# One layer of a three-mixer block on eight cores: start-up spins, order of the first splits, and place of the second query step

## The chip, the cores and the metric

The kernel runs on the 8 cores of one Trainium2 chip, four on each die. The time is the device time of the slowest core in microseconds (us). Each core has TensorE (PE; its weight loads are the row PEld), VectorE (DVE), ScalarE (ACT), GpSimd (POOL) and SyncE (SP), whose queue issues nearly all transfers.

## The reference

One layer over 512 tokens of 1024 features. The products that the change touches are the first of the layer:

```
h = rms_norm(x, norm_mix_w)
qa, ka, va, z, xbc, dt_raw, qs, ks, vs, gates = split_cols(h @ w_in)
oa = swa_sink_attention(qa, ka, va, sinks, rel_bias)
ob = ssd_mixer(z, xbc, dt_raw, ...)
oc = stick_breaking_attention(qs, ks, vs)
x = x + (sigmoid(g0)*(oa @ wo_a) + sigmoid(g1)*(ob @ wo_b) + sigmoid(g2)*(oc @ wo_c)) @ w_merge
x = x + square(relu(rms_norm(x, norm_ffn_w) @ w_ff1)) @ w_ff2
out = rms_norm(x, final_norm_w)
```

## The kernel before

Each core gives 64 tokens of the output and computes keys, values and the state-space inputs for the whole window of 512 tokens before them, four tiles of 128 tokens. No core waits for another. The weights come as pieces of 128x2048 float32 (1 MB), each read once, in the order in which `plan()` names them; SP issues their loads in that order and waits, where a buffer is not yet free, for the TensorE step that read it last.

`plan()` also writes out by hand one list of steps, STEPS. Every engine walks the same list in order and executes what of each step is its own. So an instruction stands in its engine's queue behind all that the list has before it.

Products over the whole window are made exact to about float32 by splitting: a weight w is held as w_hi (ACT copies it to the rounded type fp32r) and w_lo = w - w_hi (DVE subtracts), and x, times the norm's weight, as two such parts in `h_split`. Each block of 128 features then takes three matmuls: hi by hi, hi by lo, lo by hi.

The steps that matter here:

- `spin`: matmuls on constants, whose results nobody reads. 9 after POOL has made `ident` and `ones`, 2 more once the low part of the first x tile is there.
- `x_scale (t, part)`: x tile t times the norm's weight, into `hf` (DVE, L914; for tile 1, part 2, POOL, L680). Parts 0 and 1 have 2 of the 8 feature blocks, part 2 has 4.
- `x_make (t, part)`: ACT copies `hf` to the high part (L748), DVE subtracts to get the low part (L922).
- `split_half (n, half)`: the high and low parts of half a weight piece (ACT L738, DVE L908). The first half-piece is taken in two quarters.
- `v_part (v[t], part)`: the value product of token tile t (PE L1334): parts 0 and 1 have 6 matmuls of 128x512, part 2 has 12.
- `x_power`, `x_square`: squares of x (ACT L743) and their sums by feature block (DVE L928, L929).
- `own (qq, j)`: the query product of the own 64 tokens, in two steps of 16 matmuls (PE L1237), each reading two pieces.
- `x_sum`: PE sums the squares over features (L1294, L1296), DVE takes the mean (L933), POOL the power -0.5 (L687). POOL also copies the own tokens to `hown` here.
- `split k01_p`: both parts of the first key piece (ACT L732, DVE L901), read by the key tiles `k01[0]` and `k01[1]` (PE L1266). `drain v`: ACT scales a value tile by the result of `x_sum`. `rows`: PE turns the norm's factors into rows (L1302). `dt`: the product with the step-size weights (PE L1360).

Of the kernel before, what the change touches and what calls it, by code (L numbers as in the profile page):

```python
# [63 lines left out]
def plan():  # L64
# [11 lines left out]
    def tile(kind, i, used):  # L76
        tiles.append((kind, i, used))
        return len(tiles) - 1
# [36 lines left out]
    q_in = [(piece("w_in", 512 * j, 4, C_QS, 512, 4 * j), piece("w_in", 512 * j, 4, C_QA, 512, 4 * j)) for j in range(2)]  # L115
    qq = tile("qq", 0, [*q_in[0], *q_in[1]])
    k01_p, k01 = context("ks", C_KS, (0, 1))
    def rest(t):
        return [("x_scale", (t, 2)), ("x_make", (t, 2))]

    then(("x_scale", (0, 0)), ("x_make", (0, 0)), ("x_scale", (1, 0)), ("split_half", (0, 0)), ("x_scale", (2, 0)),
         ("x_make", (1, 0)), ("v_part", (v[0], 0)), ("x_scale", (3, 0)), ("x_make", (2, 0)), ("v_part", (v[1], 0)),
# [4 lines left out]
         *rest(1), ("x_power", 0), ("v_part", (v[0], 2)), *rest(2), ("x_power", 1), ("v_part", (v[1], 2)), *rest(3),  # L127
         ("x_square", 0), ("x_power", 2), ("x_power", 3), ("x_square", 1), ("v_part", (v[2], 2)), ("x_square", 2),
         ("x_square", 3), ("v_part", (v[3], 2)),
         ("own", (qq, 0)), ("x_sum", 0), ("split", k01_p), ("own", (qq, 1)), ("drain", v[0]), ("drain", v[1]), ("rows", 0),  # L130
         ("drain", v[2]), ("drain", v[3]), ("bias_rows", 0))
    k23_p, k23 = context("ks", C_KS + 256, (2, 3))
    z = pair("z", 0, "w_in", 0, C_Z)
    put(k01[0], ("dt", 0), first=[("drain", qq), ("split", k23_p)])
# [110 lines left out]
ON_POOL = (1, 2)  # L245
# [81 lines left out]
def build(nc, ins, out):  # L327
    with ExitStack() as ctx:
# [10 lines left out]
        def raw_home(b, a):  # L339
# [114 lines left out]
        constants, zeroed, gsum_made = sem("constants"), sem("zeroed"), sem("gsum_made")  # L454
# [4 lines left out]
        h_made, h_made_pool, h_hi, h_lo, own_copied = (  # L459
            sem(n) for n in ("h_made", "h_made_pool", "h_hi", "h_lo", "own_copied"))  # L460
# [44 lines left out]
        def made(part=None):  # L505

            if part == ON_POOL:
                return h_made_pool, 1
            parts = X_SCALED if part is None else X_SCALED[:X_SCALED.index(part) + 1]
            return h_made, sum(p != ON_POOL for p in parts)  # L510

# [125 lines left out]
        def _(g):  # L637
# [11 lines left out]
            own(g.memset(minus_half[:, :], -0.5))  # L649
            own(g.memset(ident[:, :], 0.0))  # L650
            sel(ident[:, :], ALU.not_equal, 1.0, 1, -1)
            g.memset(ones[:, :], 1.0).then_inc(constants, 1)
# [22 lines left out]
            for kind, k in STEPS:  # L675
                if kind == "x_scale" and k == ON_POOL:
                    t, part = k
                    g.wait_ge(cols_in, 16)
                    g.wait_ge(x_in[t][part], 16)
                    g.tensor_tensor(hf[:, t, X_PARTS[part], :], xin[t][:, X_PARTS[part], :], norm_weight(part),  # L680
                                    ALU.mult).then_inc(h_made_pool, 1)
                elif kind == "x_sum":
# [25 lines left out]
        def _(a):  # L708
# [15 lines left out]
            for kind, k in STEPS:  # L724
# [8 lines left out]
                elif kind == "split_half":  # L733
                    n, half = k
                    s, h = SLOTS[n][0], HI_SLOTS[n][0]
                    a.wait_ge(*((weights_in[s], 16) if half else (half_in[n], 16)))
                    for c0, c1, signal in two_parts(n, half):
                        a.activation(w_hi[h][:, c0:c1], raw[s][:, c0:c1],  # L738
                                     ACT.Copy).then_inc(first_hi if signal else weights_hi, 1)
                elif kind == "x_power":  # L740
                    a.wait_ge(*made((k, 2)))
                    a.wait_ge(*made((k, 1)))
                    a.activation(xin[k][:, :, :], xin[k][:, :, :], ACT.Square).then_inc(x_squares, 1)  # L743
                elif kind == "x_make":
                    t, part = k
                    feats = X_PARTS[part]
                    a.wait_ge(*made(k))
# [119 lines left out]
        def _(v):  # L867
# [27 lines left out]
            for kind, k in STEPS:  # L895
# [14 lines left out]
                elif kind == "x_scale":  # L910
                    t, part = k
                    if k != ON_POOL:
                        v.wait_ge(x_in[t][part], 16)
                        v.tensor_tensor(hf[:, t, X_PARTS[part], :], xin[t][:, X_PARTS[part], :], norm_weight(part),  # L914
                                        ALU.mult).then_inc(h_made, 1)
                elif kind == "x_make":
                    t, part = k
                    feats = X_PARTS[part]
                    if k == ON_POOL:
                        v.wait_ge(h_made_pool, 1)  # L920
# [710 lines left out]
```

## Time and profile before

| | us |
|---|---|
| median of 3 runs | 272.16 (271.83 to 272.18) |
| the profiled execution | 273.03 |
| span of its slowest core, core 1, first to last instruction | 271.3 |
| spans of the eight cores | 268.0 to 271.3 |
| PE busy on core 1 | 261.2 (96%) |
| DVE, ACT, POOL busy | 124.7, 81.4, 15.4 |
| bytes moved by the core's DMA engines | 82.00 MB, 302 GB/s on average |

The time exceeds the span of the slowest core by 1.73 us, which lies outside the recorded instructions. The rows further down are from this one execution; those without a core named are of core 1. A matmul's end is modelled in the profile, so distances are taken from start to start. In a timeline row the bracket gives how long the engine had been idle before it, and what ended that.

### The profile page before, as it was taken

To read this page: it belongs to the slowest core of one execution; us is meant where nothing else is said; L and a number is where in the kernel's file an instruction comes from. 1 tells how busy PE (TensorE), PEld (TensorE's weight loads), DVE (VectorE), ACT (ScalarE), POOL (GpSimd) and SP (SyncE) were. 2 spreads that over 40 slices of the span, in tenths; PEclk is the share of its full clock that TensorE was granted. 3 is DMA by queue.
4 is the path that set the end of the run, shared out by engine and by line. 5 is a ranking of instruction groups with operands and counts; after the bars stand their busy time and mean duration, and the time that the engine had idled before them with its cause. 6 is when DMAs were issued, how large, how long until landed. Compare 5 with 4: busy or idle time off the path is not lost.

```text
span 271.3 us, 3715 instructions; the slowest of 8 cores (268.0 to 271.3 us)
## 1 busy us (share of the span) xinstructions
PE 261.2 (96%) x1487; PEld 159.2 (59%) x1487; DVE 124.7 (46%) x225; ACT 81.4 (30%) x124; POOL 15.4 (6%) x35
## 2 busy tenths in 40 slices
PE   7799999999999999999999999999999999999991
PEld 6588747656647748548768787744763333333451
DVE  1697534246715784546967686358431110101012
ACT  2576039004609466534152422121000020000001
POOL 2020038000000020000000000000100000000000
PEclk9799999999999999999999999999999999999998
DMA  6999983999999999999999945999999999999941
GB/s 142 300 338 330 335 291 113 279 298 338 335 341 341 345 374 307 318 333 351 327 349 350 353 170 215 266 330 310 318 339 358 322 353 339 351 332 344 332 182 39
DMA packets 14756, 82.00 MB, mean 302 GB/s; under 512 B 1642, under 2 KB 3474, under 8 KB 6036
## 3 DMA queue, kind: packets, MB, share of 16 engines
q1 hardware_dynamic: 14516, 81.57, 90.3%
q8 instruction: 12, 0.20, 0.3%
q10 hardware_dynamic: 224, 0.20, 0.2%
q14 instruction: 4, 0.03, 0.1%
HBM read 81.49 MB, written 0.27 MB: 301 GB/s over the span
## 4 chain that ended last, share of the span: by engine, by line
PE 61%; issue 29%; DVE 3%; DMA 3%; ACT 1%; POOL 0%; POOLq 0%; SPq 0%; ACTq 0%; DVEq 0%
PE pj L1266 29%; PE pj L1237 10%; PE pj L1334 5%; PE mx L1334 4%; PE mx L1237 3%; DMA raw<-weights 3%; PE mx L1476 2%; PE mx L1484 1%; PE pj L1277 1%; DVE w_lo L901 1%; DVE xsT L880 1%; PE mx L1409 1%; PE mx L1422 1%; PE mx L1435 1%; PE mx L1360 1%
## 5 line engine op out<-in xcount | busy, mean ns | idle before, releaser
L1266 PE MATMUL pj<-h_split,w_hi 128*128 128x512 f32 x224 | 70.8, 397 | 0.0
L1266 PEld LDWEIGHTS pj<-h_split,w_hi 128*128 128x128 f32 x224 | 40.9, 188 | 11.6 <-issue 3.6
L1266 PE MATMUL pj<-h_split,w_lo 128*128 128x512 f32 x112 | 43.8, 391 | 0.0
L1237 PE MATMUL pj<-raw,hown 128*64 128x512 f32 x128 | 29.6, 599 | 0.0
L901 DVE TENSOR_TENSOR w_lo<-raw,w_hi 128x1024 fp32r<-128x1024 f32 x18 | 21.3, 1227 | 17.1 <-ACT w_hi L732 17.1
L1237 PE MATMUL pj<-raw,h2T 128*64 128x512 f32 x128 | 28.4, 594 | 0.0
L880 DVE SCALAR_TENSOR_TENSOR xsT<-tok,cols,xsT 128x509 f32<-128x509 f32 (+2 forms) x30 | 22.5, 750 | 10.2 <-ACT xsT L718 9.5
L1266 PEld LDWEIGHTS pj<-h_split,w_lo 128*128 128x128 f32 x112 | 21.0, 188 | 4.6
L732 ACT ACTIVATE w_hi<-raw 128x1024 fp32r<-128x1024 f32 x18 | 18.0, 1052 | 14.0 <-DMA raw<-weights 14.0
L1237 PE MATMUL mx<-raw,fT 128*64 128x512 f32 x96 | 22.0, 596 | 0.0
L1237 PEld LDWEIGHTS pj<-raw,h2T 128*64 128x64 f32 x128 | 9.0, 137 | 17.0 <-issue 16.9
L987 DVE TENSOR_SCALAR fr<-pj 128x512 f32<-128x512 f32 x4 | 2.8, 692 | 34.0 <-PE pj L1237 34.0
L851 ACT ACTIVATE fT<-mx 128x512 f32<-128x512 f32 x4 | 2.4, 598 | 48.9 <-PE mx L1525 48.9
L1237 PEld LDWEIGHTS pj<-raw,hown 128*64 128x64 f32 x128 | 8.3, 136 | 14.7 <-issue 14.4
L718 ACT ACTIVATE xsT<-tok,cols 128x512 f32<-128x512 f32 x10 | 8.1, 815 | 26.1 <-DVE tok L982 26.1
L1237 PEld LDWEIGHTS mx<-raw,fT 128*64 128x64 f32 x96 | 6.5, 137 | 11.9 <-issue 11.9
L1334 PE MATMUL pj<-w_hi,h_split 128*128 128x512 f32 x32 | 9.8, 429 | 2.0 <-ACT w_hi L738 2.0
L982 DVE TENSOR_TENSOR tok<-pj,rrow 128x512 f32<-128x512 f32 x10 | 6.9, 690 | 10.5 <-PE pj L1266 10.4
L816 ACT ACTIVATE xsT<-xsT 128x512 f32<-128x512 f32 x8 | 5.1, 632 | 19.1 <-DVE xsT L880 19.1
L1334 PEld LDWEIGHTS pj<-w_hi,h_split 128*128 128x128 f32 x32 | 6.4, 204 | 3.9 <-issue 2.2
L1334 PE MATMUL mx<-w_hi,h_split 128*128 128x512 f32 x32 | 8.6, 390 | 0.0
L914 DVE TENSOR_TENSOR hf<-xin,cols 128x256 f32<-128x256 f32 (+1 forms) x11 | 5.3, 491 | 6.0 <-DMA xin<-x_window 3.1
(245 smaller groups left out, 309.9 us busy)
## 6 DMA issues: line engine op xcount, KB each, us to landing
raw<-weights SPq DMA_DIRECT2D x72, 1024.0 KB, 15.3
raw<-weights SPq DMA_DIRECT2D x6, 512.0 KB, 8.4
xin<-x_window SPq DMA_DIRECT2D x8, 128.0 KB, 7.0
xin<-x_window SPq DMA_DIRECT2D x4, 256.0 KB, 8.7
trev<-rel_rows SPq DMA_DIRECT2D x2, 128.0 KB, 13.4
x_own<-x_own SPq DMA_DIRECT2D x2, 128.0 KB, 13.9
wdt<-w_dt SPq DMA_DIRECT2D x1, 128.0 KB, 15.5
out<-yout SPq DMA_DIRECT2D x1, 128.0 KB, 2.5
```

The source lines that it names most:

```text
L718: a.activation(dst, src, ACT.Identity, scale=vec[:, col:col + 1], bias=vec[:, V_CB + ct:V_CB + ct + 1]).then_inc(signal, 1)
L732: a.activation(w_hi[h][:, cols], raw[s][:, cols], ACT.Copy).then_inc(weights_hi, 1)
L816: a.activation(dst, xsT[k % 2][:, :], ACT.Silu).then_inc(conv_silu, 1)
L880: m = v.scalar_tensor_tensor(out=dst[:, d0 - t0:t1 - t0], in0=src[:, d0 - sh:t1 - sh], scalar=vec[:, col:col + 1], in1=dst[:, d0 - t0:t1 - ...
L901: v.tensor_tensor(w_lo[s][:, c], raw[s][:, c], w_hi[HI_SLOTS[k][0]][:, c].bitcast(F32), ALU.subtract).then_inc(lo_vec, 1)
L914: v.tensor_tensor(hf[:, t, X_PARTS[part], :], xin[t][:, X_PARTS[part], :], norm_weight(part), ALU.mult).then_inc(h_made, 1)
L982: v.tensor_tensor(tok[:, :], BANKS[b], rrow[:, :], ALU.mult).then_inc(bank_read[b], 1)
L987: v.tensor_scalar(fr[i % 2][:, :], BANKS[b], 0.0, None, ALU.max).then_inc(bank_read[b], 1)
L1237: m = pe.matmul(dst[OWN * h:OWN * h + OWN, first:first + cols.stop - cols.start], tokens(PIECES[n][5] + kk), w, start=opens and kk == 0, s ...
L1266: m = pe.matmul(dst, w[:, kk, :], h_rows(h, kk), start=kk == 0 and x == 0, stop=kk == KT - 1 and x == 2)
L1334: m = pe.matmul(BANKS[BANK[c]], h_rows(h, 4 * q + kk)[:, P * t:P * t + P], w[:, kk, :], start=part == 0 and x == 0 and kk == 0, stop=q == ...
L1476: m = pe.transpose(mx[:, 4 + k % 2, P * j:P * j + P], xsT[k % 2][:, P * j:P * j + P], ident[:, :])
```

## The change

The spins start as soon as POOL has filled `ones`, which is now its first constant; there are 20 of them, with `ones` as both operands, and none waits for x. In the list of steps the first half-piece's split stands ahead of the second x tile's multiply, and every multiply on DVE is followed more closely by its own split. ACT makes the high part of the part-0 tiles straight from x by a scaled copy, two instructions of 128x128 in place of one of 128x256, without waiting for DVE's multiply. The multiply that POOL did is now on DVE. `x_sum` comes ahead of `own (qq, 0)`; `own (qq, 1)` comes after the key tile `k01[0]` and `dt`. The key piece is fifth in the order of pieces, where it was seventh; the second two query pieces follow it.

```diff
     v = [tile("v", t, vs) for t in range(TT)]
-    q_in = [(piece("w_in", 512 * j, 4, C_QS, 512, 4 * j), piece("w_in", 512 * j, 4, C_QA, 512, 4 * j)) for j in range(2)]
-    qq = tile("qq", 0, [*q_in[0], *q_in[1]])
+    def queries(j):
+        return [piece("w_in", 512 * j, 4, C_QS, 512, 4 * j), piece("w_in", 512 * j, 4, C_QA, 512, 4 * j)]
+
+    q_first = queries(0)
     k01_p, k01 = context("ks", C_KS, (0, 1))
-    def rest(t):
-        return [("x_scale", (t, 2)), ("x_make", (t, 2))]
-
-    then(("x_scale", (0, 0)), ("x_make", (0, 0)), ("x_scale", (1, 0)), ("split_half", (0, 0)), ("x_scale", (2, 0)),
-         ("x_make", (1, 0)), ("v_part", (v[0], 0)), ("x_scale", (3, 0)), ("x_make", (2, 0)), ("v_part", (v[1], 0)),
+    qq = tile("qq", 0, q_first + queries(1))
+
+    then(("x_scale", (0, 0)), ("x_make", (0, 0)), ("split_half", (0, 0)), ("x_scale", (1, 0)), ("x_make", (1, 0)),
+         ("v_part", (v[0], 0)), ("x_scale", (2, 0)), ("x_make", (2, 0)), ("v_part", (v[1], 0)), ("x_scale", (3, 0)),
          ("x_make", (3, 0)), ("v_part", (v[2], 0)), ("x_scale", (0, 1)), ("split_half", (0, 1)), ("v_part", (v[3], 0)),
...
          ("x_scale", (0, 2)), ("split_half", (1, 0)), ("x_make", (0, 2)), ("v_part", (v[3], 1)), ("split_half", (1, 1)),
-         *rest(1), ("x_power", 0), ("v_part", (v[0], 2)), *rest(2), ("x_power", 1), ("v_part", (v[1], 2)), *rest(3),
+         ("x_scale", (1, 2)), ("x_scale", (2, 2)), ("x_make", (1, 2)), ("x_power", 0), ("v_part", (v[0], 2)),
+         ("x_scale", (3, 2)), ("x_make", (2, 2)), ("x_power", 1), ("v_part", (v[1], 2)), ("x_make", (3, 2)),
          ("x_square", 0), ("x_power", 2), ("x_power", 3), ("x_square", 1), ("v_part", (v[2], 2)), ("x_square", 2),
-         ("x_square", 3), ("v_part", (v[3], 2)),
-         ("own", (qq, 0)), ("x_sum", 0), ("split", k01_p), ("own", (qq, 1)), ("drain", v[0]), ("drain", v[1]), ("rows", 0),
-         ("drain", v[2]), ("drain", v[3]), ("bias_rows", 0))
+         ("x_square", 3), ("v_part", (v[3], 2)), ("x_sum", 0), ("own", (qq, 0)), ("split", k01_p), ("drain", v[0]),
+         ("drain", v[1]), ("rows", 0), ("drain", v[2]), ("drain", v[3]), ("bias_rows", 0))
     k23_p, k23 = context("ks", C_KS + 256, (2, 3))
     z = pair("z", 0, "w_in", 0, C_Z)
-    put(k01[0], ("dt", 0), first=[("drain", qq), ("split", k23_p)])
+    put(k01[0], ("dt", 0), first=[("split", k23_p)])
+    own(qq, 1)
+    drain(qq)
     kava_p = piece("w_in", 0, KT, C_KA, 256)
...
 HALVED = (0, 1, len(PIECES) - 1)
-ON_POOL = (1, 2)
 X_PARTS = [slice(0, 2), slice(2, 4), slice(4, 8)]
...
-            if part == ON_POOL:
-                return h_made_pool, 1
-            parts = X_SCALED if part is None else X_SCALED[:X_SCALED.index(part) + 1]
-            return h_made, sum(p != ON_POOL for p in parts)
+            return h_made, len(X_SCALED) if part is None else X_SCALED.index(part) + 1
...
-            own(g.memset(minus_half[:, :], -0.5))
+            g.memset(ones[:, :], 1.0).then_inc(ones_made, 1)
             own(g.memset(ident[:, :], 0.0))
             sel(ident[:, :], ALU.not_equal, 1.0, 1, -1)
-            g.memset(ones[:, :], 1.0).then_inc(constants, 1)
+            g.memset(minus_half[:, :], -0.5).then_inc(constants, 1)
             own(g.memset(tri[:, :], 1.0))
...
             for kind, k in STEPS:
-                if kind == "x_scale" and k == ON_POOL:
-                    t, part = k
-                    g.wait_ge(cols_in, 16)
-                    g.wait_ge(x_in[t][part], 16)
-                    g.tensor_tensor(hf[:, t, X_PARTS[part], :], xin[t][:, X_PARTS[part], :], norm_weight(part),
-                                    ALU.mult).then_inc(h_made_pool, 1)
-                elif kind == "x_sum":
+                if kind == "x_sum":
                     g.wait_ge(*made())
...
                     s, h = SLOTS[n][0], HI_SLOTS[n][0]
-                    a.wait_ge(*((weights_in[s], 16) if half else (half_in[n], 16)))
                     for c0, c1, signal in two_parts(n, half):
+                        a.wait_ge(*((weights_in[s], 16) if half else (half_in[n], 16)))
                         a.activation(w_hi[h][:, c0:c1], raw[s][:, c0:c1],
...
                     a.wait_ge(*made((k, 2)))
-                    a.wait_ge(*made((k, 1)))
                     a.activation(xin[k][:, :, :], xin[k][:, :, :], ACT.Square).then_inc(x_squares, 1)
...
                     feats = X_PARTS[part]
+                    if part == 0:
+                        a.wait_ge(cols_in, 16)
+                        a.wait_ge(x_in[t][part], 16)
+                        for kk in range(feats.start, feats.stop):
+                            m = a.activation(h_rows(0, kk)[:, P * t:P * t + P], xin[t][:, kk, :], ACT.Copy,
+                                             scale=vec[:, V_MIX + kk:V_MIX + kk + 1])
+                        m.then_inc(h_hi, 1)
+                        continue
                     a.wait_ge(*made(k))
...
                     t, part = k
-                    if k != ON_POOL:
-                        v.wait_ge(x_in[t][part], 16)
-                        v.tensor_tensor(hf[:, t, X_PARTS[part], :], xin[t][:, X_PARTS[part], :], norm_weight(part),
-                                        ALU.mult).then_inc(h_made, 1)
+                    v.wait_ge(x_in[t][part], 16)
+                    v.tensor_tensor(hf[:, t, X_PARTS[part], :], xin[t][:, X_PARTS[part], :], norm_weight(part),
+                                    ALU.mult).then_inc(h_made, 1)
                 elif kind == "x_make":
...
                     feats = X_PARTS[part]
-                    if k == ON_POOL:
-                        v.wait_ge(h_made_pool, 1)
                     v.wait_ge(h_hi, X_MADE.index(k) + 1)
+                    if part == 0:
+                        v.wait_ge(*made(k))
                     v.tensor_tensor(h_part(1, t, feats), feature_pairs(hf[:, t, feats, :]),
...
                 for _ in range(n):
-                    pe.matmul(mx[:, 5, 0:P], ones[:, :], ident[:, :], start=True, stop=True)
-
+                    pe.matmul(mx[:, 5, 0:P], ones[:, :], ones[:, :], start=True, stop=True)
+
+            pe.wait_ge(ones_made, 1)
+            spin(20)
             pe.wait_ge(constants, 1)
-            spin(9)
-            pe.wait_ge(h_lo, 1)
-            spin(2)
             for kind, k in STEPS:
...
                     pe.wait_ge(*made())
-                    pe.wait_ge(h_made_pool, 1)
                     for kk in range(KT):
```

## Rows read from the trace of the kernel before

**Rows 1.** Spans and granted clock of all cores

```profile
core 1: 271.3 us, clock 0.990
core 3: 268.0 us, clock 0.999
core 4: 270.0 us, clock 0.995
core 7: 270.9 us, clock 0.990
```

**Rows 2.** Waits of PE, the longest after the first weights: total us, times, longest

```profile
PE mx L1538 <- ACT y_sq L857: 0.8, 1, 0.8
```

**Rows 3.** Timeline of PE: start us, us, instruction, tiles, count

```profile
2.01 4.89 PE L1284 MATMUL mx<-ident,ones 128*128 128x128 f32 x22 [2.01 <-POOL ones L652]
8.90 1.53 PE L1334 MATMUL pj<-w_hi,h_split 128*128 128x512 f32 x4 [2.00 <-ACT w_hi L738]
...
11.08 1.91 PE L1334 MATMUL pj<-w_hi,h_split 128*128 128x512 f32 x4
...
13.55 1.09 PE L1334 MATMUL mx<-w_hi,h_split 128*128 128x512 f32 x4
...
14.93 1.07 PE L1334 MATMUL mx<-w_hi,h_split 128*128 128x512 f32 x4
```

**Rows 4.** Windows: us, PE busy (records), granted clock, DMA share, GB/s

```profile
10.00:11.00 1.00, 1.00 (x4) 0.50 0.89 301
```

**Rows 5.** Timeline of ACT and DVE around the first weights

```profile
8.13 1.15 ACT L738 ACTIVATE w_hi<-raw 128x512 fp32r<-128x512 f32 x2 [3.23 <-DMA raw<-weights]
8.50 0.42 DVE L914 TENSOR_TENSOR hf<-xin,cols 128x256 f32<-128x256 f32 x1 [3.14 <-DMA xin<-x_window]
...
8.84 1.28 DVE L908 TENSOR_TENSOR w_lo<-raw,w_hi 128x512 fp32r<-128x512 f32 x2
...
10.38 0.42 DVE L922 TENSOR_TENSOR h_split<-hf,h_split 128x256 fp32r<-128x256 f32 x1
```

**Rows 6.** Timeline of core 4 over the same stretch

```profile
7.08 1.15 ACT L738 ACTIVATE w_hi<-raw 128x512 fp32r<-128x512 f32 x2 [2.42 <-DMA raw<-weights]
...
8.61 1.29 DVE L908 TENSOR_TENSOR w_lo<-raw,w_hi 128x512 fp32r<-128x512 f32 x2
...
10.63 1.20 PE L1334 MATMUL pj<-w_hi,h_split 128*128 128x512 f32 x4 [0.17 <-DVE h_split L922]
...
12.12 1.09 PE L1334 MATMUL mx<-w_hi,h_split 128*128 128x512 f32 x4
```

**Rows 7.** Timeline: the last sums of squares and the PE steps after the values

```profile
30.80 0.29 DVE L929 TENSOR_TENSOR sums<-xin 128x128 f32<-128x128 f32 x1
...
32.70 3.65 PE L1237 MATMUL mx<-raw,hown 128*64 128x512 f32 x16
...
36.28 1.05 PE L1294 MATMUL mx<-ones,sums 128*128 128x1 f32 x8
```

**Rows 8.** Timeline of core 4: its last sum of squares

```profile
30.99 0.29 DVE L929 TENSOR_TENSOR sums<-xin 128x128 f32<-128x128 f32 x1
```

**Rows 9.** Timeline: the multiply on POOL and the DVE rows beside and after it

```profile
17.51 1.75 POOL L680 TENSOR_TENSOR hf<-xin,cols 128x512 f32<-128x512 f32 x1 [15.05 <-DMA xin<-x_window]
...
18.28 1.53 DVE L922 TENSOR_TENSOR h_split<-hf,h_split 128x512 fp32r<-128x512 f32 x1
...
20.87 0.68 DVE L922 TENSOR_TENSOR h_split<-hf,h_split 128x512 fp32r<-128x512 f32 x1
```

**Rows 10.** Timeline: the key piece's split, the means' power, rows, the first key tile

```profile
35.19 2.00 ACT L732 ACTIVATE w_hi<-raw 128x1024 fp32r<-128x1024 f32 x2 [8.48 <-DMA raw<-weights]
...
37.84 2.10 POOL L687 TENSOR_TENSOR stat<-stat,minus_half 128x5 f32<-128x5 f32 x1 [13.02 <-DVE stat L933]
...
40.97 0.65 PE L1302 MATMUL mx<-ident,stat 128*128 128x128 f32 x4
...
41.96 0.73 PE L1266 MATMUL pj<-h_split,w_hi 128*128 128x512 f32 x2
```

More of the change, by code:

```diff
@@ L452, in build @@
         bank_read = {b: sem("bank_read%d" % b) for b in range(5)}
-        constants, zeroed, gsum_made = sem("constants"), sem("zeroed"), sem("gsum_made")
+        ones_made, constants, zeroed, gsum_made = sem("ones_made"), sem("constants"), sem("zeroed"), sem("gsum_made")
         stat_cleared = sem("stat_cleared")
@@ L458, in build @@
         rows_spread, rows_made = sem("rows_spread"), sem("rows_made")
-        h_made, h_made_pool, h_hi, h_lo, own_copied = (
-            sem(n) for n in ("h_made", "h_made_pool", "h_hi", "h_lo", "own_copied"))
+        h_made, h_hi, h_lo, own_copied = (sem(n) for n in ("h_made", "h_hi", "h_lo", "own_copied"))
         ka_copied, ka_turned, kd_ready, c_turned, c_tap, c_read, c_silu = (
```

## The prediction

> **What bounds the kernel now.** I read the waits of TensorE first. Two are long: 2.01 us until POOL has its constants and 2.00 us until the first split weights [rows 3]. The longest that follows is 0.8 us near the end [rows 2]. So from the first value product to the end TensorE works without a gap, and the time of a core is the moment when that work gets going plus a constant. I checked the constant on two cores. The third value tile starts at 13.55 on core 1 and at 12.12 on core 4; their spans are 271.3 and 270.0 [rows 1, 3, 6]. That leaves 257.75 and 257.9. The eight spans differ by 3.3 us at most, and all of that arises before the third tile.
>
> Next I read what happens in those first 13.5 us. On core 1 the weights land late: ACT begins their high part at 8.13, after 3.23 us without work, and TensorE begins at 8.90 after 2.00 us idle [rows 3, 5]. About a microsecond later the granted clock is 0.50, the 1.2 GHz level [rows 4]; the third tile runs at full speed again. The second tile's six matmuls run inside that stretch and take 13.55 - 11.08 = 2.47 us. The third tile's six run at 2.4 GHz and take 14.93 - 13.55 = 1.38 us [rows 3]. Core 7, with span 270.9, has the same mean clock of 0.990; core 4, 270.0, and core 3, 268.0, have more [rows 1]. So the cores that set the time are those with late weights that also lose the clock.
>
> On core 4 the clock holds and something else costs. Its w_hi is begun at 7.08, so the first quarter is there 0.6 us later, but DVE starts the low part at 8.61, because the multiply of the second x tile stands ahead of it and waits for its transfer. The second tile therefore starts at 10.63, and the third 1.49 later [rows 6].
>
> The profiled execution took 273.03, its span 271.3, so 1.73 lies around it. The median of the runs shown is 0.87 under it. I make the sum on the profiled execution and then carry it over.
>
> **The change, part by part.**
>
> *Spins.* `ones` is now POOL's first constant. The wait for POOL that ended at 2.01 [rows 3] should end near 1.1, since three instructions ahead of it go. The 22 records of 11 spins took 4.89 us, 0.22 each, with the low level for most of it [rows 3]. Twenty spins are 40 records: 8.9 us if all are low, 4.4 if all ran at twice the pace. They end between 5.5 and 10.0. Some will be high, as they were before, so I take 8.0 to 9.0. On core 1 that closes all but about half a microsecond of the 2.00 us gap and leaves the start at 8.90. If they end at 10.0, the first value tile starts 1.1 later there, but it then runs at 1.38, so the second starts at 11.4 in place of 11.0: 0.4 us for the upper bound. On a core whose weights are there by 6.7 the spins are in the way for 1.3 to 2.3 us, and for 3.3 at worst. Such a core has about 3 us to spare (core 3, rows 1), so this costs nothing unless the upper bound holds.
>
> *The order of the first splits.* On core 1 DVE can begin the low part when the first quarter of w_hi is there, 8.84 as now [rows 5]. Behind it stand the multiply and the low part of the second x tile: 8.84 + 1.28 + 0.42 + 0.42 = 10.96. Now that low part is begun at 10.38 and ends at 10.80, so the new order is 0.16 later here: the multiply that filled an idle moment at 8.50 [rows 5] goes behind the split. The second tile starts at 10.96 instead of 11.08, the third at 10.96 + 1.38 = 12.34 instead of 13.55. **The gain on core 1 is 1.2 us, and nearly all of it is the clock.** On core 4 the same chain is 7.08 + 0.6 + 1.29 + 0.84 = 9.8, so the second tile could start 0.8 earlier than 10.63 [rows 6], and the third at 11.2, or at 11.8 if the spins end at 9.0.
>
> A page weighs the same price. By the Trainium skill, page "TensorE: Matmul & The Clock Gate", section "Wait — 56ns, not 53.3ns?", a 512-column matmul starts every 426.7 ns cold and every 215.7 ns warm. Six of them would then lose 1.27 us where the rows give 2.47 - 1.38 = 1.09, and the sum for core 1 would be 0.2 us larger. I use the rows.
>
> *ACT's scaled copies.* No row has a 128x128 one. The nearest row from above is the split's quarter, 128x512 in 0.6 us [rows 5]; the floor is nothing. Two of them cost between 0 and 1.2 us per tile in place of one 128x256 copy; that copy is of the order of DVE's 0.42 for that shape. I take 0.6 for the pair, a size nearer the copy it replaces. They run on ACT while DVE is busy with the 1.28 us split, so the first pair is hidden. If the pair took 1.2, it would end on core 1 at 9.28 + 1.2 = 10.5, level with DVE's multiply. Without that cover it would cost 0.2.
>
> *POOL's multiply to DVE.* It adds 0.68 us to DVE, the time of a 128x512 row. But while POOL multiplied for 1.75 us, a DVE subtraction took 1.53 where the same form takes 0.68 otherwise [rows 9]. So DVE gives 0.68 and gets 0.85 back, which I count as nothing. If the stretch does not come back, the squares end 0.7 later. What that meets is the next item.
>
> *`x_sum` ahead of the first query step.* This is the only place where a wait loses its cover. `x_sum` needs the last sum of squares. That is ready at 31.09 on core 1 and at 31.28 on core 4 [rows 7, 8]. TensorE finishes the values at 32.70, and today a query step of 36.28 - 32.70 = 3.58 stands between [rows 7]. Behind the waiting `x_sum` stands everything TensorE has. From the third tile to the end of the values it is 32.70 - 13.55 = 19.15 us. So core 1 arrives at 12.34 + 19.15 = 31.5, and the sums, at 31.1 to 31.3, are just there. Core 4 arrives at 11.2 + 19.15 = 30.35, or 30.95 behind late spins, and waits until 31.3 or 31.4. Its gain is thus eaten. From the end of the values to the end of the span it is 271.3 - 32.70 = 238.6 us, so core 4 ends at 31.4 + 238.6 = 270.0, as before. Core 1 ends at 31.5 + 238.6 = 270.1.
>
> *The key tile between the query steps.* The same instructions in another order on TensorE. Its weights: the key piece now lands at or before 35.19, where ACT was waiting for it [rows 10], and two pieces move behind it; at the 301 GB/s of the window [rows 4] 2 MB are 7 us, so it comes near 28. ACT takes 2.0. DVE, behind the mean of `x_sum`, begins no later than POOL's power did, 37.84 - 36.28 = 1.56 after the start of `x_sum` [rows 7, 10], and takes twice the 1.28 of half a piece [rows 5]: done near 35.6. Between 32.70 and the key tile at 41.96 lie two query steps and 9.26 - 7.16 = 2.1 us of small products; with one query step fewer the tile starts at 31.5 + 2.1 + 3.58 = 37.2. That is 1.6 us of cover, so nothing. POOL's power takes 2.10 and was over at 39.94 while `rows` ran at 40.97 [rows 10]; behind the query step it still has 3.58 - 2.10 less about 0.4 of handing over: 1.1 us of cover, as now. The second query step needs its pieces some 10 us later than their landing. On SP the wait for the bias row comes free over 4 us earlier, as the key tile does, and pieces 10 to 13 go out sooner; two later pieces take buffers freed by `dt` instead of by the query step, which is 4 us later than now, behind 4 MB still in flight. TensorE waits for no transfer either way.
>
> **The sum.** Core 1 falls by 1.2 to 270.1, core 4 stays at 270.0, core 7 (270.9, same clock as core 1) falls by about as much to 269.8. The slowest is 270.1, and with the 1.73 the same execution would read 271.8 in place of 273.0. The median, 0.87 under the profile, has a deciding core near 270.4. If all of that difference is earlier weights, the gain there is again 1.2. If it is that core 4's kind of core decides, the floor of 270.0 allows 0.4 or 0.5. I take 0.95, nearer the first, since earlier weights come with earlier x tiles, which move the sums and so the floor. **Forecast: 271.2 us**, own range 270.6 to 271.6.
>
> **The rivals.** A change of 0.2%, 0.54 us, is about what a measurement of this kernel tells from none.
>
> *The gain stops at the sums of squares* (18%). Cores that kept their clock decide the unprofiled runs, and they now wait at `x_sum`. For it: core 4's last sum at 31.28 equals its arrival before, 12.12 + 19.15 = 31.27. Against it: with four times 1.4 us of additions behind the last x tile, it moves with the transfers. Time: 272.16 less 0.4, 271.8.
>
> *The clock is lost all the same* (7%). Core 1 has half a microsecond idle before 8.90 and 10.96 - 8.90 - 1.38 = 0.7 before the second tile, 1.2 us against 2.0 before. If the level still falls in this stretch, the 1.1 us go again and only 0.1 is won: 272.0. The Trainium skill, page "TensorE: Matmul & The Clock Gate", section "What's actually happening", says that the count of matmuls at the lower level differs from run to run of one kernel. By that, single executions would show this even if the median does not.
>
> *Slower: `x_sum` waits* (13%). One mechanism: the chain multiply, high part, low part, squares on DVE and ACT ends late. Each microsecond beyond 31.5 on any core is a microsecond of the kernel, where 3.58 us were free. From 33.2 on it decides: 33.2 + 238.6 + 1.73 - 0.87 = 272.7. That needs 1.9 us more than core 4's 31.28. The multiply without its refund is 0.7, four longer pairs on ACT up to 2.4. Against it: both would have to stand in the chain in full. Time: about 272.9.
>
> *More than the forecast* (5%). The floor of the sums moves too, and all cores meet at spins ending near 8.0: 8.0 + 2.8 + 19.15 + 238.6 + 0.86 = 269.4 at the very least; I put 270.4.
>
> **How the numbers follow.** The forecast has 57%. Faster by more than 0.2% is under 271.62: forecast and the larger gain, 0.62. Within it: the first two rivals, 0.25. Slower, above 272.70: 0.13. The range from 270.3 to 272.6 leaves out the slower case and the far end of the larger gain.
>
> **What would show it.** In the profile after: spins from about 1.1, ending 8.0 to 9.0; granted clock 1.00 on every core from the first value tile; DVE's first w_lo right behind the first w_hi; the third tile at 12.3 on the latest core; TensorE reaching `x_sum` within 0.3 of the last sum, with a short wait there on early cores; spans of the eight cores closer together, 269.5 to 270.1; no wait ahead of the first key tile. I am wrong if the slowest core had kept its clock before, if the wait at `x_sum` is over 1 us, or if TensorE waits for a piece between 36 and 60 us.

## The result, and the profile after

The kernel after took 271.33 us (median of 19 runs), beside 272.20 for the kernel before in the same comparison (19 runs). The ratio is 0.9964, 95% interval 0.9954 to 0.9974: faster by 0.36%. The profiled execution took 271.55, its span is 269.8, and 1.75 lies around it. Executions in which the cores of one die ran at a much lower mean granted clock than the others (one of the 19 of after, at 308.41, and two of the 35 of before beside the first four experiments) are left out of ratios and counts, and during eight of the twelve experiments below the cores of every execution, of the kernel before too, had mean clocks of 0.91 to 0.98 (in one experiment down to 0.82), so of these eight only stretches of the traces are used in which the same matmuls last as long as elsewhere.

The spans and clocks of the eight cores, to be held against [rows 1]:

```profile
core 0: 269.0 us, clock 0.997
core 1: 269.8 us, clock 0.997
core 2: 268.7 us, clock 0.994
core 3: 269.1 us, clock 0.997
core 4: 268.7 us, clock 0.993
core 5: 267.9 us, clock 0.998
core 6: 268.3 us, clock 0.995
core 7: 269.5 us, clock 0.993
```

The slowest core went from 271.3 to 269.8, and the distance between the cores from 3.3 to 1.9 us. The start-up of TensorE on core 1, against [rows 3]:

```profile
1.06 6.87 PE L1282 MATMUL mx<-ones 128*128 128x128 f32 x40 [1.06 <-POOL ones L647]
8.30 1.40 PE L1331 MATMUL pj<-w_hi,h_split 128*128 128x512 f32 x4 [0.37 <-ACT w_hi L730]
...
10.40 1.21 PE L1331 MATMUL pj<-w_hi,h_split 128*128 128x512 f32 x4 [0.24 <-DVE h_split L920]
```

And the timeline of core 7, whose third tile is the latest of the eight:

```profile
8.51 1.38 PE L1331 MATMUL pj<-w_hi,h_split 128*128 128x512 f32 x4 [0.31 <-ACT w_hi L730]
9.72 0.63 PE L1331 MATMUL pj<-w_lo,h_split 128*128 128x512 f32 x2
10.61 1.18 PE L1331 MATMUL pj<-w_hi,h_split 128*128 128x512 f32 x4 [0.25 <-DVE h_split L920]
```

The spins last until the weights are nearly there: 2.00 us idle ahead of the first value tile on core 1 became 0.37. Four matmuls of the second tile take 1.21 where they took 1.91, and in this trace no value matmul on any core runs at the lower level. (On core 1 the first weights also came earlier than in the trace of before: ACT begins them at 7.52, there at 8.13.) The granted clock in the window that stood at 0.50 [rows 4] (columns as there; between PE and clock: PEld, DVE, ACT, POOL):

```profile
10.00:11.00 1.00, 0.76 (x4) 0.51 (x4) 0.90 (x3) 1.00 (x3) 0.00 (x0) 1.00 0.81 247
```

At the other end of the start-up the sums of squares, which `x_sum` reads. First core 1, then core 2, where TensorE waits (PEld is its weight load):

```profile
30.05 0.29 DVE L927 TENSOR_TENSOR sums<-xin 128x128 f32<-128x128 f32 x1
...
30.97 0.95 PE L1291 MATMUL mx<-ones,sums 128*128 128x1 f32 x8
31.85 0.28 PE L1293 MATMUL mx<-ones,sums 128*64 128x1 f32 x4
31.99 3.63 PE L1235 MATMUL mx<-raw,hown 128*64 128x512 f32 x16
```

```profile
29.84 0.29 DVE L927 TENSOR_TENSOR sums<-xin 128x128 f32<-128x128 f32 x1
30.18 0.97 PEld L1291 LDWEIGHTS mx<-ones,sums 128*128 128x128 f32 x8 [0.45 <-DVE sums L927]
```

Cores 2, 3 and 5 wait there, 0.36 to 0.45 us; none of them decides. One wait is new, near the end of core 1:

```profile
260.02 3.67 PE L1253 MATMUL mx<-raw,fT 128*64 128x256 f32 x32 [0.36 <-DMA raw<-weights]
```

### The profile page after: what moved, and what is told of

Same layout as the page of the kernel before. It is cut to its first block, busy times and chain, and to the rows that moved or that the text cites. A ratio compares the mean times of both kernels' runs of the same rounds, so it can differ in the third digit from the quotient of the medians.

```text
span 269.8 us, 3756 instructions; the slowest of 8 cores (267.9 to 269.8 us)
## 1 busy us (share of the span) xinstructions
PE 261.7 (97%) x1505; PEld 160.6 (60%) x1505; DVE 125.0 (46%) x226; ACT 82.2 (30%) x128; POOL 13.5 (5%) x34
## 4 chain that ended last, share of the span: by engine, by line
PE 61%; issue 29%; DVE 4%; DMA 2%; ACT 1%; POOL 0%; POOLq 0%; SPq 0%; ACTq 0%; DVEq 0%
PE pj L1264 29%; PE pj L1235 10%; PE mx L1331 4%; PE pj L1331 4%; PE mx L1235 3%; DMA raw<-weights 2%; PE mx L1472 2%; PE mx L1480 1%; PE pj L1275 1%; DVE w_lo L900 1%; DVE xsT L879 1%; PE mx L1405 1%; PE mx L1418 1%; PE mx L1431 1%; PE mx L1356 1%
## 5 line engine op out<-in xcount | busy, mean ns | idle before, releaser
L974 DVE TENSOR_TENSOR ks<-pj,rrow 128x512 f32<-128x512 f32 x4 | 2.8, 691 | 15.8 <-PE pj L1264 15.8
L1331 PE MATMUL pj<-w_hi,h_split 128*128 128x512 f32 x32 | 9.0, 400 | 0.6 <-ACT w_hi L730 0.4
L1282 PE MATMUL mx<-ones 128*128 128x128 f32 x40 | 6.9, 353 | 1.1 <-POOL ones L647 1.1
```

What stands on the lines that cost most here:

```text
L974: v.tensor_tensor(ks[:, i, :], BANKS[b], rrow[:, :], ALU.mult).then_inc(bank_read[b], 1)
L1282: pe.matmul(mx[:, 5, 0:P], ones[:, :], ones[:, :], start=True, stop=True)
L1331: m = pe.matmul(BANKS[BANK[c]], h_rows(h, 4 * q + kk)[:, P * t:P * t + P], w[:, kk, :], start=part == 0 and x == 0 and kk == 0, stop=q == ...
```

## The experiments

The first four ran side by side, 12 times each; the kernel before took 272.46 there. The row "after" is from the comparison above, with its own runs of before. Beside each ratio I give what all core-runs (runs times 8 cores) show. "Low" is a mean granted clock of 0.991 or less, as on cores 1 and 7 in [rows 1].

| kernel | us | ratio to before, 95% | low core-runs | slowest span, median |
|---|---|---|---|---|
| before (33 runs, beside the four below) | | | 38 of 264 | 270.6 |
| after (18 runs) | 271.33 | 0.9964 (0.9954 to 0.9974) | 0 of 144 | 269.6 |
| spins alone | 271.7 | 0.9973 (0.9961 to 0.9984) | 0 of 96 | 269.9 |
| first splits alone | 272.52 | 1.0005 (0.999 to 1.002) | 19 of 96 | 270.8 |
| spins and splits | 271.5 | 0.9969 (0.9954 to 0.9984) | 0 of 96 | 269.8 |
| all but the spins | 272.1 | 0.9986 (0.9974 to 0.9999) | 13 of 96 | 270.4 |

In the kernel before, the low core-runs have a median span of 270.6, the others 268.9; 24 of the 33 runs contain a low core, and in 22 of these a low core is the slowest.

**Spins alone.** The kernel before with the new start-up matmuls and nothing else.

```diff
-            own(g.memset(minus_half[:, :], -0.5))
+            g.memset(ones[:, :], 1.0).then_inc(ones_made, 1)
...
-            g.memset(ones[:, :], 1.0).then_inc(constants, 1)
+            g.memset(minus_half[:, :], -0.5).then_inc(constants, 1)
...
-                    pe.matmul(mx[:, 5, 0:P], ones[:, :], ident[:, :], start=True, stop=True)
+                    pe.matmul(mx[:, 5, 0:P], ones[:, :], ones[:, :], start=True, stop=True)
...
+            pe.wait_ge(ones_made, 1)
+            spin(20)
             pe.wait_ge(constants, 1)
-            spin(9)
-            pe.wait_ge(h_lo, 1)
-            spin(2)
```

> The kernel before with the new spins alone (20, from the first constant on). Theory 1, the clock makes the gain: about 0.9 us faster, ratio 0.9966, and no core under a mean clock of 0.992 in any run; the second value tile still starts late, behind the low parts. Theory 2, the order of the splits makes the gain: ratio 0.999 to 1.000, since the late cores lose at the multiply ahead of the split.

Measured: 0.9973, no low core. By the medians the spins alone give three quarters of the gain (0.27 of 0.36%); the two intervals overlap.

**The first splits alone.** Spins as before; of the list of steps only the first three lines are new, with ACT's scaled copies.

```diff
-    then(("x_scale", (0, 0)), ("x_make", (0, 0)), ("x_scale", (1, 0)), ("split_half", (0, 0)), ("x_scale", (2, 0)),
+    then(("x_scale", (0, 0)), ("x_make", (0, 0)), ("split_half", (0, 0)), ("x_scale", (1, 0)),
...
+                    if part == 0:
+                        a.wait_ge(cols_in, 16)
```

> The kernel before with the new order of the first splits and ACT's scaled copies alone; spins, POOL's multiply and query steps as before. Theory 1: some cores still fall to a mean clock of 0.990 and set the time, ratio 0.999 to 1.000. Theory 2: ratio 0.9966.

Measured: 1.0005, no gain. 19 of 96 core-runs are low, where before has 38 of 264. Cores 3 and 6 of its trace show a second form of the loss, and they are its slowest cores (270.2 and 270.1). Core 6:

```profile
2.02 5.06 PE L1294 MATMUL mx<-ident,ones 128*128 128x128 f32 x22 [2.02 <-POOL ones L652]
7.64 2.08 PE L1344 MATMUL pj<-w_hi,h_split 128*128 128x512 f32 x4 [0.56 <-ACT w_hi L738]
9.52 1.05 PE L1344 MATMUL pj<-w_lo,h_split 128*128 128x512 f32 x2
10.37 1.62 PE L1344 MATMUL pj<-w_hi,h_split 128*128 128x512 f32 x4
```

TensorE was idle for 0.56 us only. Its matmuls are at the low level from the first spin to beyond 10.37: the spins start 0.21 us apart up to the last one, where on core 1 of the same trace they go to 0.11 from 5.1 us on, and four value matmuls take 2.08 where core 1 of after has 1.40. Here the level had not risen yet, and the first tile pays. This form does not show in the mean granted clock, which is 0.995 on both cores, so the counts of low core-runs miss it. For it there are only the traces: the three with 11 spins (24 cores) have two cores whose whole first tile is at the low level in this way and four whose granted clock fell to 0.50; the nine with 20 spins (72 cores, those further down included) have none of either, and on each of these cores the pace of the spins doubles before they end, at 4.0 to 7.4 us.

**Spins and splits.** The two edits above together.

> The kernel before with both: new spins, new order of the splits; POOL's multiply and the query steps as before. If the two make the whole gain, the ratio is that of the full change, 0.9964. If the early x_sum costs time on cores whose sums are late, it is lower than that, by up to 0.4 us (0.9950).

Measured: 0.9969. On top of the spins the splits add 0.04%, which is nothing that can be told.

**All but the spins.** The kernel after with the 11 old spins.

```diff
                 for _ in range(n):
-                    pe.matmul(mx[:, 5, 0:P], ones[:, :], ones[:, :], start=True, stop=True)
+                    pe.matmul(mx[:, 5, 0:P], ones[:, :], ident[:, :], start=True, stop=True)
...
             pe.wait_ge(ones_made, 1)
-            spin(20)
             pe.wait_ge(constants, 1)
+            spin(9)
+            pe.wait_ge(h_lo, 1)
+            spin(2)
```

> The full change with the spins of before (9 after the constants, 2 behind the first low part of x). Theory 1: cores with late weights lose the clock again, mean clock near 0.990 on them, ratio 0.999 to 1.000. Theory 2: ratio stays near 0.9964.

Measured: 0.9986; the low cores are back, 13 of 96, and in 8 of the 12 runs one of them is the slowest. In its trace cores 3 and 7, the two slowest (270.5 and 270.3), lose the clock. Core 7 idles 2.22 us:

```profile
8.35 2.07 PE L1333 MATMUL pj<-w_hi,h_split 128*128 128x512 f32 x4 [2.22 <-ACT w_hi L730]
```

Cores 3 and 5 idled almost equally long, core 3 1.60 and core 5 1.63 us. Core 3 fell to 0.50 in the window from 10 to 11, core 5 held 1.00. Core 3, and behind it core 5:

```profile
10.00:11.00 1.00, 1.00 (x4) 0.60 (x3) 0.90 (x3) 0.35 (x2) 0.00 (x0) 0.50 0.97 306
```

```profile
10.00:11.00 1.00, 0.76 (x4) 0.32 (x3) 0.90 (x3) 0.77 (x3) 0.00 (x0) 1.00 1.01 303
```

So the length of the idle time alone does not decide it.

**Fourteen spins.** The kernel after with `spin(14)`. It ran twice, the first time beside the two kernels that follow.

```diff
-            spin(20)
+            spin(14)
```

> The full change with 14 spins instead of 20, ending some 1.5 to 2.5 us sooner, near 5.5 to 6.5. If the spins only have to bridge the wait for the weights, late cores are again 2 us without work, some fall to a mean clock of 0.990 and the ratio is 0.998 to 1.000. If an early start alone were enough, ratio 0.9964.

> The kernel after with 14 spins in place of 20. They end near 6.0 to 7.4 us; where the first weights land late, TensorE is idle for 1.0 to 2.1 us before the first value tile. Theory (the gain is the cover of that idle time, which keeps the clock): cores with late weights show a mean clock of 0.991 or less again, in some tenths of the core-runs as in the kernel with the old spins (13 of 96), with spans near 270.4, and the slowest is near 270.4: ratio 0.998 to 1.000. Rival (an early start of the spins is enough, their number does not matter): no core at 0.991 or less, slowest span 269.6 to 269.8, ratio 0.996 to 0.998.

The totals decide nothing (289.73 beside 289.99 for the kernel before, and 287.05 beside 287.54, where the runs of before spread from 283 to 290). The start-up can be read in the traces, since the lowered granted clock of this series begins later than 17 us there. In the first, core 3 idles 2.11 us and its first tile runs low; in the second, core 5 does so after 2.71:

```profile
9.16 2.08 PE L1331 MATMUL pj<-w_hi,h_split 128*128 128x512 f32 x4 [2.71 <-ACT w_hi L730]
11.04 1.05 PE L1331 MATMUL pj<-w_lo,h_split 128*128 128x512 f32 x2
```

Core 7 of the first trace idles 1.62 us, cores 3 and 6 of the second 1.57 and 1.71, and they keep the level (1.39 and 1.40 for four on the latter two). An early start is thus not enough: where the spins end two microseconds before the weights, the clock can still fall. How much time it costs over many runs was not measured.

**The old place of the query steps.** The kernel after with `x_sum` behind the first query step, the second query step ahead of the key tile, and the key piece seventh in the order of pieces again. It also ran twice.

```diff
-    q_first = queries(0)
+    qq = tile("qq", 0, queries(0) + queries(1))
     k01_p, k01 = context("ks", C_KS, (0, 1))
-    qq = tile("qq", 0, q_first + queries(1))
...
-         ("x_square", 3), ("v_part", (v[3], 2)), ("x_sum", 0), ("own", (qq, 0)), ("split", k01_p), ("drain", v[0]),
+         ("x_square", 3), ("v_part", (v[3], 2)), ("own", (qq, 0)), ("x_sum", 0), ("split", k01_p), ("own", (qq, 1)), ("drain", v[0]),
...
-    put(k01[0], ("dt", 0), first=[("split", k23_p)])
-    own(qq, 1)
-    drain(qq)
+    put(k01[0], ("dt", 0), first=[("drain", qq), ("split", k23_p)])
```

> The full change with the piece order and the query, key and x_sum steps of before. Theory 1, these moves are worth nothing: within 0.1 us of the full change, ratio near 0.9964. Theory 2, x_sum ahead of the query step costs a wait on some cores: this kernel is the faster by 0.2 to 0.4 us, 0.9955.

> The kernel after with one part undone: a query step stands between the value products and the sum of the squares again, and the second query step ahead of the first key tile. Theory (the gain is the clock, the query steps give nothing): no wait of TensorE on the sums, on rows or on the key tile over 0.3 us; the two waits of 0.36 and 0.45 us on cores 2 and 3 go, but those cores do not decide. Slowest span 269.6 to 269.8 as after, ratio to before 0.996 to 0.998, as the kernel after. Rival (the place of the query steps holds part of the gain): at least 0.4 us slower than the kernel after, ratio 0.998 to 1.000. Second rival (the waits at the sums decide in most runs of after): 0.3 us faster than after, ratio 0.9945 to 0.996.

The totals can't be compared (289.93 beside 289.99, and 287.6 beside 287.54). The trace says what the place is worth. Core 1 of the second run:

```profile
28.78 0.61 PE L1328 MATMUL mx<-w_lo,h_split 128*128 128x512 f32 x2
...
32.91 1.05 PE L1288 MATMUL mx<-ones,sums 128*128 128x1 f32 x8
...
46.11 0.74 PE L1261 MATMUL pj<-h_split,w_hi 128*128 128x512 f32 x2
```

The row at 28.78 is the last of the values, that at 46.11 the second key tile: 17.33 us for the sum, two query steps, the first key tile and `dt`. In the kernel after, core 7, the same work goes from 30.66 to 47.80, 17.14 us:

```profile
30.66 0.62 PE L1331 MATMUL mx<-w_lo,h_split 128*128 128x512 f32 x2
31.12 0.95 PE L1291 MATMUL mx<-ones,sums 128*128 128x1 f32 x8
...
47.80 0.73 PE L1264 MATMUL pj<-h_split,w_hi 128*128 128x512 f32 x2
```

The new order is 0.19 us shorter where TensorE does not wait for the sums (core 0 of both traces gives 17.33 and 17.14 too), and about 0.2 longer where it waits 0.4. The second figure is the difference of the two, not a measurement.

**The sum behind the query step, the rest as after.** Only `x_sum` and `own (qq, 0)` change places.

```diff
-         ("x_square", 3), ("v_part", (v[3], 2)), ("x_sum", 0), ("own", (qq, 0)), ("split", k01_p), ("drain", v[0]),
+         ("x_square", 3), ("v_part", (v[3], 2)), ("own", (qq, 0)), ("x_sum", 0), ("split", k01_p), ("drain", v[0]),
```

> The full change with x_sum behind the first query step, all else as in it. On cores whose last sum was late, the wait of 0.36 to 0.45 us at x_sum is gone. If such a core sets the time, 0.1 to 0.4 us faster; if late first weights do, no difference. POOL's power then has no query step behind it and the step rows comes straight after: up to 2 us slower.

Every core now waits 2.45 us for POOL's power ahead of `rows`, more than the 2 us expected. The total (295.53 beside 289.99) is not used. On core 0:

```profile
35.51 2.10 POOL L679 TENSOR_TENSOR stat<-stat,minus_half 128x5 f32<-128x5 f32 x1 [12.84 <-DVE stat L931]
```

```profile
37.66 1.06 PE L1299 MATMUL mx<-ident,stat 128*128 128x128 f32 x4 [2.45 <-POOL stat L679]
```

So a query step has to stand between `x_sum` and `rows`: moving `x_sum` ahead is what pays for moving the second query step away. The four small matmuls after that wait take 1.06 instead of 0.65, because the wait also costs the clock. The window behind it on core 0 (columns: PE, granted clock, DMA share, GB/s):

```profile
38.00:40.00 2.00, 2.00 (x8) 0.50 0.42 176
```

The granted clock falls to 0.50 on all eight cores, at 37.1 to 40.6 us, and on none in the traces of after and of the old query steps that ran beside this one. On core 0 the distance from the first key tile to `dt` is 8.08 us (39.39 to 47.47) where after has 5.67 (36.19 to 41.86), so the wait costs about as much again behind it.

**The multiply back on POOL.** The kernel after with `x_scale (1, 2)` on POOL again.

```diff
+                if kind == "x_scale" and k == ON_POOL:
...
+                    g.tensor_tensor(hf[:, t, X_PARTS[part], :], xin[t][:, X_PARTS[part], :], norm_weight(part),
+                                    ALU.mult).then_inc(h_made_pool, 1)
```

> The kernel after with only the multiply of part 2 of the second x tile back on POOL. Theory (neutral for the time, since TensorE does not wait there; the sums of squares move): POOL's multiply takes 1.7 to 1.8 us and stretches one or two DVE instructions beside it from 0.68 to 1.5; the last sum of squares comes 0.0 to 0.5 us later than in the kernel after, up to two more cores wait 0.3 to 0.8 us at the sum; the slowest span changes by less than 0.2 us, ratio 0.996 to 0.998. Rival (taking the multiply from POOL is what made the sums a microsecond earlier than forecast, and so carries part of the gain): last sums 0.7 to 1.0 us later, waits of 1.0 us or more at the sum on several cores, slowest span 270.2 or more, ratio 0.998 or more.

Neither came: the last sums are not later. DVE's chain from the low part of `split_half (1, 0)` to the last sum of squares takes at least 12.51 us with POOL's help, 13.15 in after, and 13.65 in before and in the kernel with the first splits alone. So the new order of the later steps shortens it by 1.1, and the multiply on DVE takes 0.6 of that back. On the eight cores the last sum started at 28.40 to 30.25, beside 28.70 to 30.26 in after, and no core waited at `x_sum`. The multiply itself took 1.04 to 2.06 us and lay beside a DVE instruction on every core. On six cores that was the low part of a half-piece, which took 1.82 to 2.06 where it takes 1.22 alone. On core 4 it was DVE's multiply, which took 1.53 where it takes 0.68:

```profile
18.60 2.06 POOL L683 TENSOR_TENSOR hf<-xin,cols 128x512 f32<-128x512 f32 x1 [16.25 <-DMA xin<-x_window]
19.68 1.53 DVE L925 TENSOR_TENSOR hf<-xin,cols 128x512 f32<-128x512 f32 x1
```

With the multiply on POOL the chain takes 12.51 to 12.64 on six cores, 13.05 on core 1 and 13.69 on core 4, against at least 13.15 in after. So it is 0.5 to 0.6 us shorter on most cores, although DVE is held up beside POOL's multiply, and 0.5 longer where the two multiplies meet. That no core waited at `x_sum` counts for cores 0 to 3 only: on cores 4 to 7 a lowered granted clock held TensorE back, and it came there at 31.2 to 33.3. What the place of the multiply does to the kernel's time was not settled (287.09 beside 287.54).

**The first half-piece as two quarters.** A candidate beyond the change: the first load is issued in two, and ACT begins on the first quarter.

```diff
+                if (n, half) == (0, 0):
+                    q = HALF // 2
+                    sy.dma_start(raw[s][:, 0:q], half_of(0, 0)[:, 0:q]).then_inc(first_in, 16)
+                    sy.dma_start(raw[s][:, q:HALF], half_of(0, 0)[:, q:HALF]).then_inc(half_in[0], 16)
+                    return
```

> The kernel after with the load of the first half-piece issued as two quarters, so that ACT can begin on the first quarter while the second is in flight. Theory (a core's time is the start of its third value tile plus a constant): ACT begins 0.5 to 0.8 us earlier, the spins, which end at 7.3 to 8.4, take half of it back; first value tile 0.2 to 0.6 earlier on the latest core, slowest span 269.2 to 269.5, ratio 0.9945 to 0.996. Rival (the transfers in flight share the same rate, so the first quarter lands with the half, or one more issue on SP delays the x tiles by as much): no change or up to 0.3 us later, ratio 0.996 to 0.998.

The first quarter is there early, the second is not. ACT on core 7:

```profile
4.49 0.63 ACT L736 ACTIVATE w_hi<-raw 128x512 fp32r<-128x512 f32 x1
...
7.46 0.63 ACT L736 ACTIVATE w_hi<-raw 128x512 fp32r<-128x512 f32 x1 [2.34 <-DMA raw<-weights]
```

The second quarter's copy starts at 5.71 to 7.82 on the seven cores that wait for it; in after the copy of the whole half starts at 5.29 to 7.73. Cores 5 and 7 run one value matmul and idle again, 0.67 and 0.55 us. The latest third tile is at 11.59, 0.5 earlier than 12.08; but on core 0 the last sum comes at 31.23 and TensorE waits there until 31.57, later than any `x_sum` of after. No gain was shown (287.53 beside 287.54, undecided).

**The kernel after once more,** beside the first runs of the old query steps, the fourteen spins and the sum behind the query step.

> The full change unaltered, beside the others on this chip: 0.9964 within 0.001.

It took 289.74 beside 289.99 for the kernel before, a ratio of 0.999 where 0.9964 was expected. The gain was not seen in this series, and for want of comparable totals that neither confirms nor refutes it. None of the variants was shown to beat the kernel after.

## Why the prediction was right, and where it was off

Forecast 271.2 us, measured 271.33: faster, by about what was forecast. Its main step is shown. Part of the closeness is luck. The sum gave 271.8 for the profiled execution, which took 271.55, and the 0.95 that carries it to the median was a choice between 1.2 and about 0.45. Core 1's weights came 0.6 us earlier in the profiled execution of after, and a late wait of 0.36 that I had not foreseen took back part of it. The eight spans were to lie between 269.5 and 270.1 and lie between 267.9 and 269.8: the sum gave cores 1, 4 and 7 too late (270.1, 270.0 and 269.8, measured 269.8, 268.7 and 269.5).

- *A core's time is the start of its third tile plus a constant.* Held within some tenths: 257.57 to 257.88 on the eight cores of before, 257.35 to 257.97 in after. The wider spread in after comes from the waits at `x_sum` and at the last piece. Third tile at 12.08 at the latest (forecast 12.3), before 13.55.
- *The gain is the clock, through the spins.* Shown from both sides: the spins alone give 0.27%, the change without them 0.14%, and the low cores are gone exactly in the kernels that have them. The rival that the clock is lost all the same is refuted: 0 of 144. But I saw only half of the mechanism. I blamed the idle time; the experiment with the splits alone shows that the level can also rise too late. An early start and more spins cover both, the second by the traces alone. How much of the gain belongs to each form was not measured.
- *The page's price for it.* By the Trainium skill, page "TensorE: Matmul & The Clock Gate", section "Wait — 56ns, not 53.3ns?", a matmul of 512 columns starts every 426.7 ns cold and every 215.7 warm. The trace agrees for the single matmul: in the low stretch of core 1 the value matmuls start 0.43 us apart (11.08, 11.51, 11.94), and 0.23 apart in the third tile. The tile as a whole lost less. It took 2.47 us before and takes 1.51 after (to the third tile's start at 11.91), 0.96 less, where I had 1.09 and an estimate of six times the page's difference gives 1.27: the last of the six took 0.33 again, and in after the second matmul starts 0.34 behind the first.
- *The spins end at 8.0 to 9.0.* They ended at 7.3 to 8.4; their pace doubles between 4.4 and 6.5 us. Cores with early weights were held up, core 2 by 2.1 us (first quarter copied at 5.9, first tile at 8.00), and it cost nothing, as forecast.
- *The order of the splits is 0.16 later on core 1 and no gain of its own.* DVE's low part came right behind the high part, 8.19 behind 7.52, and the second tile 2.10 after the first, where I had 2.06. Alone: 1.0005.
- *ACT's pair costs 0.6.* The first took 0.69, the later ones 1.85 for three pairs; hidden, as forecast.
- *The sums of squares at 31.1 to 31.4.* This is the term that was furthest off. They came at 28.70 to 30.26 (starts), so core 4 did not stay at 270.0 but fell to 268.7. I had taken their time from before and moved nothing. DVE begins the low part of `split_half (1, 0)` at 15.55 to 17.11 where it was 15.62 to 17.35 (on core 4 at 16.54 instead of 17.35), and its chain from there is 0.5 shorter: the order of the part-2 steps, which I had costed at nothing, gives 1.1 and the multiply takes 0.6. The time did not show it, because in the profiled execution core 1, not core 4, decides in after too.
- *POOL's multiply is neutral.* Off by 0.6 us of DVE's chain: what DVE gets back does not make up for what it gives. It stayed off the path that sets the end; the three cores that wait for the sums do not decide.
- *Waits at `x_sum` on early cores, within 0.3 of the last sum.* Right on place, 0.36 to 0.45 in size, and on cores that don't decide.
- *The key tile between the query steps: nothing.* It started at 36.55 on core 1 (forecast 37.2) and waited for nothing. The order as a whole was worth 0.19 us where nothing waits, which I had not seen; the constant of cores 0, 4, 6 and 7 is 257.35 to 257.46 instead of 257.7.
- *TensorE waits for no transfer.* Wrong by 0.36 us, at 260 us on core 1. TensorE starts on the last piece at 260.02 instead of 261.50, and would have started at 259.66. On core 7 the wait did not arise. A further gain at the start would meet this.

What stays open: why one core kept the level after 1.63 us without work and another lost it after 1.60, and how the remaining 0.09% between the spins alone and the full change divides. The intervals overlap; the 0.19 us of the order is 0.07% by the traces, and the splits' 0.04% is within the noise.

## What to carry over

When a kernel on eight cores ends on whichever core started last, tabulate the start of its steady stretch and the granted clock for each core: if the late ones are also the slow-clocked ones, work that only keeps TensorE busy from its first microsecond until the data arrive pays on just these cores. Before crediting a reordering, ask which chain sets the time of the data it now waits for, and follow that chain through the change too. A step moved off one place needs another in its stead wherever a wait was hidden behind it: here 2.45 us lay bare, and the clock fell behind it.

## What the runs showed of the chip

- The granted clock in the windows did not show the low level with which TensorE starts. On core 6 of the kernel with the splits alone the column reads 1.00 from 8 to 11 us, while four matmuls last 2.08. For the start-up the duration of a matmul is the better witness.

```profile
8.00:9.00 1.00, 1.00 (x3) 0.83 (x3) 1.00 (x3) 0.95 (x5) 0.00 (x0) 1.00 1.01 377
9.00:10.00 1.00, 1.00 (x4) 0.71 (x3) 0.90 (x3) 0.48 (x3) 0.00 (x0) 1.00 1.11 245
```

- Idle times of 1.60 and 1.63 us ahead of the first value tile in one execution ended with the level lost on one core and kept on the other. There, over all the traces of this case, it was lost after 1.90, 2.00, 2.11, 2.22 and 2.71 us without work, and kept after 1.39, 1.47, 1.53, 1.57, 1.62 and 1.71. Further on, the eight waits of 2.45 us ahead of `rows` all cost the level.
- A load issued as two was not there sooner as a whole: ACT copied the first quarter up to 3.4 us before the second arrived.
